# Experts' rows: value rows of the first token block gathered beside the next key rows, head pair by head pair

## The chip, the cores and the metric

One core of a Trainium2 chip runs the whole kernel. The metric is the device time of one execution in microseconds (us). The core has five engines with queues of their own: TensorE (PE, matmuls; its weight loads are PEld), VectorE (DVE), ScalarE (ACT), GpSimd (POOL) and SyncE (SP), and sixteen DMA engines that move data between the chip's memory and SBUF. Engines wait for each other only by semaphores.

## The reference, cut to what matters

The kernel computes one layer of a hybrid decoder: attention and a state-space mixer, cross-attention, then expert retrieval (PEER). It does so for 256 prompt tokens (two blocks of 128) and 8 sample tokens. Only the last part is touched. For each token there are 8 heads; each head picks 16 of 128 x 128 experts, so a token has 128 experts. An expert is one key row `u` and one value row `v`, 2048 floats (8 KB) each:

```python
q = (xb @ w_pq).reshape(PEER_BLOCK, PEER_HEADS, 2, half)
s1 = jnp.einsum('thd,kd->thk', q[:, :, 0], k1).astype(F32)
s2 = jnp.einsum('thd,kd->thk', q[:, :, 1], k2).astype(F32)
t1, i1 = lax.top_k(s1, PEER_TOPK)
t2, i2 = lax.top_k(s2, PEER_TOPK)
cand = (t1[..., :, None] + t2[..., None, :]).reshape(PEER_BLOCK, PEER_HEADS, PEER_TOPK * PEER_TOPK)
top, pos = lax.top_k(cand, PEER_TOPK)
eidx = jnp.take_along_axis(cidx, pos, axis=-1)
g = jax.nn.softmax(top, axis=-1)
u = u_tab[eidx]
v = v_tab[eidx]
a = jax.nn.gelu(jnp.einsum('thkd,td->thk', u, xb).astype(F32))
return jnp.einsum('thk,thkd->td', (g * a).astype(v.dtype), v)
```

## The kernel before, in words

**Queries and scores.** The query projection has 16 tiles (`pe_queries`); tiles 4q to 4q+3 hold heads 2q and 2q+1. ScalarE copies each tile out (`act_queries`). For block 0 the key scores of quarter q (a pair of heads) are four small products (`pe_key_scores`), placed one tile behind the quarter's last: after the fifth, ninth and thirteenth tile, and after the last.

**Retrieval.** VectorE does it by quarters, in three pieces: `dve_keys` (the two top-16 lists), `dve_candidates` (the top 16 of 256 sums) and `dve_experts` (the expert numbers, written to the index list `EIX`). There are four quarters for block 0, four for block 1, and one retrieval for the samples (`LAST`). Semaphore `tk` counts the steps.

**Slots and gathers.** Eight slots of 1 MB in SBUF: four in the weights' ring, two in `m_t`, two in `mk_t`. One gather is an indirect DMA from POOL (L1907) that fetches one row of 8 KB for each of 128 tokens, one expert of each. POOL issues gathers strictly in turn; before each it waits until the slot's last user is done: `peer_used` counts VectorE's uses, `v_used` TensorE's.

**Key rows** are multiplied with the token's input and summed by one VectorE instruction (a dot: L1991, L1999, L2008). **Value rows** are summed by TensorE (`pe_weighted`, L2040): the row of one slot times a diagonal matrix of the 128 tokens' weights, eight matmul records for four banks. ScalarE makes the diagonals (`act_diagonals`, L2026), four at a time. The weights of a value row are softmax times gelu of the dot; so a value row can be summed only after its own dot, the softmax and the gelu.

**Order.** Block 0: the first 16 key rows go through four slots only, while the ring still holds query weights, and lie between the four retrievals of block 0; the other 112 go through all eight slots one after the other (singles). Then the softmax weights of all 128 experts, and one gelu over all 128 dots. After that come pairs: slot 2j takes a key row of block 1 (VectorE), slot 2j+1 a value row of block 0 (TensorE). A group is four pairs, numbered from 0; groups 0 to 31 pair all of block 1's keys with all of block 0's values, and block 1's retrieval lies between their dots. Groups 32 to 35 hold the samples' 8 key and 8 value rows beside values of block 1, and the last 14 groups are values on both sides: 56 are summed on VectorE (`dve_paired_sums`), the rest on TensorE.

**The samples' experts.** The samples' retrieval runs on 64 partitions (8 heads x 8 tokens). `pe_samples_experts` turns its numbers and weights into one column per slot by eight small matmuls; it stands in TensorE's program between the value rows of groups 25 and 26 and waits for the samples' weights, which VectorE makes after the dots of group 24.

**What sets the order** is the program of each engine, written out by hand at the end of the kernel (`@block.tensor`, `@block.scalar`, `@block.vector`); no planner is involved.

## Time and profile before

| what | value |
|---|---|
| times of three runs | 2650.17, 2651.91, 2649.76 us (median 2650.17) |
| profiled execution, span from first to last instruction | 2649.8 us |
| its own time outside the span | not given apart; the runs' median is 0.4 above the span |
| TensorE, VectorE, ScalarE, POOL busy | 1998.2, 1320.3, 290.8, 1010.2 us |
| gathers (software queue) | 582.35 MB, 53.5% of the 16 DMA engines' span |
| chain that ended last | PE 50%, DMA 33%, VectorE 7%, issue 6% |

The page also cuts the span into 40 slices of 66 us. Each digit is a busy share in tenths (9 is 90% or more); the line of GB/s is what the DMA engines moved. The experts' stage begins around slice 19; from slice 21 on the line stands at 410 to 425 GB/s. The timeline of an engine lists its instructions with start, length, line, operation, tile and, in brackets, the idle time before and what ended it.

### The profile page before, as it was taken

Reading aid. Unit: us, or ns where it says so; the run is one execution under the profiler, and the core shown is the slowest. Engines: PE = TensorE matmul, PEld = TensorE weight load, DVE = VectorE, ACT = ScalarE, POOL = GpSimd, SP = SyncE. Lnnn points to the kernel's source line nnn. Section 1 sums busy time; section 2 is a strip of 40 time slices with the busy share of each in tenths; the row PEclk is TensorE's granted clock in tenths of the full one; section 3 lists DMA queues with packets and bytes.
Section 4 is the critical chain, followed back from the end, with each engine's and each line's share of the span. In section 5 each row is a group of like instructions: output and inputs, shape, how many; then the busy total and the mean of one; then the engine's idle time right before and its main releaser. Section 6 shows DMA issues by size and latency. Waiting matters only on the chain.

```text
span 2649.8 us, 23042 instructions
## 1 busy us (share of the span) xinstructions
PE 1998.2 (75%) x7591; PEld 1263.1 (48%) x7591; DVE 1320.3 (50%) x2263; ACT 290.8 (11%) x735; POOL 1010.2 (38%) x1039
## 2 busy tenths in 40 slices
PE   8999999779999998899920001777777777777776
PEld 6887777555668785488820000222222222222222
DVE  4103556647431102013799998556555454545444
ACT  1001111124310001002010000000000010111000
POOL 2004666544200000000348878454454454445442
PEclk9999999779999999899965555999999999999999
DMA  8443333133334448743879999999999999999997
GB/s 343 141 148 136 112 105 118 69 122 88 96 127 155 147 142 316 287 142 128 318 271 421 424 424 410 424 425 425 424 424 425 424 425 425 424 424 424 425 424 311
DMA packets 107288, 757.97 MB, mean 286 GB/s; under 512 B 12952, under 2 KB 12984, under 8 KB 17800
## 3 DMA queue, kind: packets, MB, share of 16 engines
q0 software_dynamic: 82720, 582.35, 53.5%
q1 hardware_dynamic: 24496, 174.71, 18.2%
q8 instruction: 39, 0.64, 0.1%
q14 instruction: 33, 0.27, 0.0%
HBM read 748.72 MB, written 12.48 MB: 287 GB/s over the span
## 4 chain that ended last, share of the span: by engine, by line
PE 50%; DMA 33%; DVE 7%; issue 6%; POOL 2%; ACT 1%; POOLq 0%; DVEq 0%; SPq 0%; ACTq 0%
PE bank L337 15%; DMA sb_mk_t<-in_peer_v,sb_z_t 15%; DMA sb_m_t<-in_peer_v,sb_z_t 11%; PE bank L2040 7%; PE bank L326 5%; PE bank L672 4%; PE bank L665 4%; PE bank L1681 4%; DVE sb_ring L1999 2%; DMA sb_mk_t<-in_peer_u,sb_z_t 2%; DMA sb_ring<-in_peer_u,sb_z_t 1%; PE bank L548 1%; DMA sb_ring<-in_w_z 1%; PE bank L613 1%; PE bank L1205 1%
## 5 line engine op out<-in xcount | busy, mean ns | idle before, releaser
L2040 PE MATMUL bank<-sb_ring,sb_con 128*128 128x512 f32 x800 | 373.5, 611 | 422.5 <-DMA sb_ring<-in_peer_v,sb_z_t 418.6
L2040 PEld LDWEIGHTS bank<-sb_ring,sb_con 128*128 128x128 f32 x800 | 145.6, 192 | 649.3 <-issue 463.0
L1907 POOL DMA_INDIRECT sb_ring<-in_peer_u,sb_z_t x124 | 198.1, 1597 | 89.8 <-issue 25.4
L2040 PE MATMUL bank<-sb_mk_t,sb_con 128*128 128x512 f32 x400 | 184.7, 604 | 61.9 <-DMA sb_mk_t<-in_peer_v,sb_z_t 61.9
L2040 PE MATMUL bank<-sb_m_t,sb_con 128*128 128x512 f32 x400 | 186.4, 609 | 58.2 <-DMA sb_m_t<-in_peer_v,sb_z_t 58.2
L337 PE MATMUL bank<-sb_x_t,sb_ring 128*128 128x264 f32 x1024 | 228.2, 386 | 0.0
L1907 POOL DMA_INDIRECT sb_ring<-in_peer_v,sb_z_t x132 | 143.2, 1085 | 193.7 <-PE bank L2040 165.7
L337 PEld LDWEIGHTS bank<-sb_x_t,sb_ring 128*128 128x128 f32 x1024 | 194.6, 190 | 33.3
L2008 DVE SCALAR_TENSOR_TENSOR sb_ring<-sb_ring,sb_y_t 128x2048 f32<-128x2048 f32 x64 | 146.5, 2294 | 112.3 <-DMA sb_ring<-in_peer_u,sb_z_t 111.2
L337 PE MATMUL bank<-sb_y_t,sb_ring 128*128 128x264 f32 x768 | 171.2, 386 | 0.0
L2026 ACT ACTIVATE sb_con<-sb_con,sb_h_t 128x128 f32<-128x128 f32 x196 | 77.8, 401 | 840.1 <-PE bank L2040 839.4
L337 PEld LDWEIGHTS bank<-sb_y_t,sb_ring 128*128 128x128 f32 x768 | 145.9, 190 | 25.0
L2040 PEld LDWEIGHTS bank<-sb_mk_t,sb_con 128*128 128x128 f32 x400 | 71.9, 189 | 174.5 <-ACT sb_con L2026 89.8
L2040 PEld LDWEIGHTS bank<-sb_m_t,sb_con 128*128 128x128 f32 x400 | 72.5, 191 | 171.8 <-issue 82.7
L1913 POOL COPY sb_z_t<-sb_z_t 128x8 int32<-128x8 int32 x4 | 0.8, 199 | 392.4 <-DVE sb_z_t L1826 389.6
L1999 DVE SCALAR_TENSOR_TENSOR sb_ring<-sb_ring,sb_y_t 128x2048 f32<-128x2048 f32 x56 | 125.3, 2288 | 1.3 <-DMA sb_ring<-in_peer_u,sb_z_t 0.9
L1907 POOL DMA_INDIRECT sb_mk_t<-in_peer_v,sb_z_t x66 | 74.3, 1126 | 126.6 <-PE bank L2040 113.3
L389 DVE TENSOR_TENSOR sb_h_t<-sb_h_t,bank 128x264 f32 x32 | 13.7, 427 | 215.1 <-PE bank L337 136.1
L665 PE MATMUL bank<-sb_m_t,sb_ring 128*128 128x256 f32 x512 | 116.4, 386 | 3.9 <-DMA sb_ring<-in_w_xk 3.9
L672 PE MATMUL bank<-sb_ring,sb_m_t 128*128 128x256 f32 x512 | 119.0, 392 | 0.0
L1907 POOL DMA_INDIRECT sb_m_t<-in_peer_u,sb_z_t x70 | 98.2, 1403 | 53.0 <-DVE sb_m_t L1991 32.9
L1907 POOL DMA_INDIRECT sb_m_t<-in_peer_v,sb_z_t x66 | 71.3, 1081 | 123.1 <-PE bank L2040 112.4
(439 smaller groups left out, 3081.0 us busy)
## 6 DMA issues: line engine op xcount, KB each, us to landing
sb_ring<-in_w_z SPq DMA_DIRECT2D x28, 1024.0 KB, 4.9
...
```

Of the source, the lines that this page charges most:

```text
L326: mm = pe.matmul(bank[k % 4][:, 0:src.shape[2]], lhsT=R[:, s, t, :], rhs=src[:, t, :], start=(t == 0), stop=(t == kts - 1))
L337: mm = pe.matmul(bank[k][:, 0:src.shape[2]], lhsT=R[:, s, t, :], rhs=src[:, t, :], start=(t == 0), stop=(t == kts - 1))
L548: mm = pe.matmul(bank[4 + part][:, 0:NT], lhsT=BT[32 * jj:32 * jj + 32, part, q, :], rhs=Z[32 * jj:32 * jj + 32, U0 + q, :], start=True, s ...
L613: mm = pe.matmul(bank[6][32 * jj:32 * jj + 32, 0:TP], lhsT=CT[:, part, j, :], rhs=h[j % 2], start=(part == 0), stop=(part == 1), tile_posi ...
L665: mm = pe.matmul(bank[n % 4][:, 0:TP], lhsT=R[:, s, t, :], rhs=M[:, t, :], start=(t == 0), stop=(t == KT - 1))
L672: mm = pe.matmul(bank[n % 4][:, 0:TP], lhsT=M[:, t, b * P:(b + 1) * P], rhs=R[:, s:s + 2, t, :], start=(t == 0), stop=(t == KT - 1))
L1681: mm = pe.matmul(bank[n % 4][:, 0:NT], lhsT=R[:, s, t, :], rhs=X[:, t, :], start=(t == 0), stop=(t == KT - 1))
L1907: pool.indirect_dma_start(SLOT[slot], None, A[table], bass.IndirectOffsetOnAxis(IXS[half][:, k:k + 1], 0))\
L1999: dve.scalar_tensor_tensor(out=SLOT[k], in0=SLOT[k], scalar=1.0, in1=XN[0], op0=ALU.mult, op1=ALU.mult, accum_out=ACTV[:, bass.ds(i * NSLO ...
L2008: dve.scalar_tensor_tensor(out=SLOT[k], in0=SLOT[k], scalar=1.0, in1=XN[1], op0=ALU.mult, op1=ALU.mult, accum_out=ACTV[:, bass.ds(i * 4 + ...
L2026: act.activation(DIAG[j], ident, ACT.Copy, scale=WGT[blk][:, bass.ds(i * 4 + (j + col), 1)])\
L2040: mm = pe.matmul(bank[b0 + q][:, :], lhsT=DIAG[j], rhs=SLOT[k][:, q * 512:(q + 1) * 512], start=start, stop=stop)
```

## The change

Block 0's value rows no longer wait for all of block 0's key rows. Softmax, gelu and weights are done by quarters (32 experts, a pair of heads) for both blocks. The first 40 key rows (`LEAD`) are gathered alone, 24 of them through the four early slots; from then on key row 40 + n is paired with value row n, through block 0 into block 1. Groups 0 to 53 are such pairs, 54 to 57 hold the samples' rows, 58 to 60 are values on both sides: 12 on VectorE, and 244 of the 256 value rows on TensorE.

VectorE's program: first retrieval, 12 dots, second retrieval, 16 dots, the first weights, 8 dots, the first product of weights and gelu, 4 dots; then each later retrieval in its three pieces between the dots of eight groups, with the weights and the product of the quarter before. The samples' weights come after the dots of group 50, and `pe_samples_experts` stands between the value rows of groups 49 and 50. ScalarE waits for quarter p's product before the diagonals of group 8p - 1; the last of these waits, before group 55, is for a product that VectorE makes after the samples' eight dots (groups 54 and 55).

The key scores of quarter 0 are placed behind the fourth tile instead of the fifth. Scratch of the last normalisation of block 0 and two banks of the samples' experts change places.

```diff
+        SCORES_AFTER = (3, 8, 12, 15)
...
-                if n == 4:
+                if n == 3:
                     pe.wait_ge(S("hn_act"), 12)
                     pe.wait_ge(S("ld_keys"), 16)
-                if n >= 4 and n % 4 == 0:
-                    pe.wait_ge(S("evac"), base + n)
-                    pe_key_scores(pe, 0, n // 4 - 1, 3 + n // 4)
...
+                if n in SCORES_AFTER:
+                    q = SCORES_AFTER.index(n)
+                    pe.wait_ge(S("evac"), base + 4 * q + 4)
+                    pe_key_scores(pe, 0, q, 4 + q)
...
         def pe_samples_experts(pe):
             pe.wait_ge(S("ex_act"), 4)
             pe.wait_ge(S("tk"), RETRIEVAL[LAST][3] + marks(1)[2] - 1)
-            pe.wait_ge(S("wt"), 9)
+            pe.wait_ge(S("wt_s"), 3)
+            pe.wait_ge(S("v_out"), 4)
...
+        EARLY, LEAD = 24, 40
+        N_DVE = 12
+        PAIRED = 2 * SLOTS - LEAD
+        ALL = PAIRED + 2 * PH + N_DVE
...
+        SAMPLES_Q, LAST_Q = PAIRED // 4, (PAIRED + 2 * PH) // 4
...
+            def pairs_at(q, half, table):
+
+                for j in range(4):
+                    pool.wait_ge(S("peer_used"), LEAD + 4 * q + j - 3)
+                    gather(table, half, j, 2 * j)
+                    pool.wait_ge(S("v_used"), 4 * q + j - 3)
+                    gather("peer_v", half, 4 + j, 2 * j + 1)
+
+            def first_pairs():
+
+                half = indices(0, 0, EIX[0][:, LEAD:LEAD + 4], EIX[0][:, 0:4])
+                for j in range(4):
+                    pool.wait_ge(S("peer_used"), LEAD - NSLOT + 2 * j + 1)
+                    gather("peer_u", half, j, 2 * j)
+                    pool.wait_ge(S("peer_used"), LEAD - NSLOT + 2 * j + 2)
+                    gather("peer_v", half, 4 + j, 2 * j + 1)
+
+            def paired(lo, hi):
+
+                u, v = (LEAD + 8 * lo) // SLOTS, 8 * lo // SLOTS
+                with pool.Fori(lo, hi) as i:
+                    for step in range(2):
+                        half = indices(i, step, EIX[u][:, bass.ds(i * 8 + (LEAD + 4 * step - u * SLOTS), 4)],
+                                       EIX[v][:, bass.ds(i * 8 + (4 * step - v * SLOTS), 4)])
+                        pairs(half, "peer_u")
...
+            single(EARLY)
+            pool.wait_ge(S("tk"), RETRIEVAL[1][3] + marks(2)[2])
+            single(EARLY + NSLOT)
+            first_pairs()
...
-            pe_weighted_loop(pe, 4, first + 1, PAIRS // 4 + 1)
+            pe_weighted_loop(pe, 4, first + 1, 50)
+            pe_samples_experts(pe)
+            pe_weighted_loop(pe, 4, 50, LAST_Q + 1)
             pe_samples_sums(pe)
...
             act_queries(act)
             act_samples_expand(act)
             act_keys(act, 1)
-            act_softmax(act, 0)
+            act_softmax(act, 1)
...
+            act_diagonals(act, 47, 49)
+            act_softmax(act, LAST)
+            act_diagonals(act, 49, 55)
+            act_gelu(act, 7)
+            act.wait_ge(S("wgt"), 8)
+            act_diagonals(act, 55, 57)
+            act_gelu(act, LAST)
...
             dve_retrieve(dve, 0)
-            dve_early_dots(dve, 0, 4)
+            dve_dots(dve, 0, 12)
             dve_retrieve(dve, 1)
...
+            dve_dots(dve, 12, 28)
             dve_weights(dve, 0)
...
+            dve_dots(dve, 28, 36)
             dve_gelu(dve, 0)
...
+            dve_dots(dve, 36, LEAD)
+
+            for part in range(2, 2 * PARTS):
+                at = 8 * part - 16
+                dve_keys(dve, part)
+                dve_paired_dots(dve, at, at + 1)
+                dve_candidates(dve, part)
+                dve_paired_dots(dve, at + 1, at + 3)
+                dve_experts(dve, part)
...
+                    dve_paired_dots(dve, at + 3, at + 5)
+                dve_weights(dve, part - 1)
+                dve_paired_dots(dve, at + 5, at + 6)
...
+                dve_paired_dots(dve, at + 6, at + 7)
+                dve_gelu(dve, part - 1)
+                dve_paired_dots(dve, at + 7, at + 8)
             dve_keys(dve, LAST)
...
+            dve_paired_dots(dve, 50, 51)
+            dve_weights(dve, LAST)
+            dve_paired_dots(dve, 51, 52)
             dve_samples_experts(dve)
...
+            dve_paired_dots(dve, 53, SAMPLES_Q)
             dve_samples_dots(dve)
-            dve_add_sums(dve, 0)
-            dve_gelu(dve, 2)
+            dve_gelu(dve, LAST - 1)
+            dve_gelu(dve, LAST)
             dve_samples_sums(dve)
```

## Rows read from the trace of the kernel before

**Rows 1.** Busy us per engine in stretches; then TensorE clock, DMA share, GB/s.

```profile
1264.00:1310.00 46.00, 46.00 (x213) 39.40 (x212) 33.50 (x90) 2.94 (x7) 7.96 (x10) 1.00 0.86 343
...
1364.00:1377.00 13.00, 0.00 (x0) 0.00 (x0) 12.38 (x22) 1.86 (x3) 2.91 (x2) 0.50 0.03 7
...
1377.00:1630.00 253.00, 0.00 (x0) 0.00 (x0) 249.38 (x278) 0.00 (x0) 210.04 (x116) 0.50 1.01 420
...
1630.00:1650.00 20.00, 5.06 (x6) 2.19 (x7) 15.10 (x15) 1.59 (x5) 17.56 (x12) 0.50 0.95 376
...
1650.00:2634.00 984.00, 739.20 (x1603) 287.38 (x1601) 523.94 (x587) 87.07 (x209) 464.55 (x488) 1.00 1.01 423
```

**Rows 2.** Timeline of TensorE: start, us, line, operation, count, idle before.

```profile
1644.94 9.96 PE L2040 MATMUL bank<-sb_ring,sb_con 128*128 128x512 f32 x16 [297.43 <-DMA sb_ring<-in_peer_v,sb_z_t]
...
1659.71 3.70 PE L2040 MATMUL bank<-sb_mk_t,sb_con 128*128 128x512 f32 x8 [1.24 <-DMA sb_mk_t<-in_peer_v,sb_z_t]
...
2117.05 3.69 PE L2040 MATMUL bank<-sb_mk_t,sb_con 128*128 128x512 f32 x8 [1.29 <-DMA sb_mk_t<-in_peer_v,sb_z_t]
...
2284.99 3.70 PE L2040 MATMUL bank<-sb_ring,sb_con 128*128 128x512 f32 x8 [1.23 <-DMA sb_ring<-in_peer_v,sb_z_t]
...
2366.51 5.39 PE L2040 MATMUL bank<-sb_ring,sb_con 128*128 128x512 f32 x8 [3.60 <-DMA sb_ring<-in_peer_v,sb_z_t]
```

**Rows 3.** Timeline of POOL: three gather issues.

```profile
1270.86 1.00 POOL L1907 DMA_INDIRECT sb_m_t<-in_peer_u,sb_z_t  x1 [0.27 <-POOL sb_z_t L1913]
...
1310.01 2.27 POOL L1907 DMA_INDIRECT sb_m_t<-in_peer_u,sb_z_t  x1 [17.82 <-DVE sb_m_t L1991]
...
2269.73 1.14 POOL L1907 DMA_INDIRECT sb_ring<-in_peer_v,sb_z_t  x1 [2.54 <-PE bank L2040]
```

**Rows 4.** Timeline of VectorE at the start of the experts.

```profile
1253.99 0.87 DVE L1750 MAX8 sb_h_t<-sb_h_t 128x8 f32<-128x128 f32 x4 [26.39 <-ACT sb_h_t L1708]
...
1276.54 2.29 DVE L1991 SCALAR_TENSOR_TENSOR sb_m_t<-sb_m_t,sb_y_t 128x2048 f32<-128x2048 f32 x1 [6.21 <-DMA sb_m_t<-in_peer_u,sb_z_t]
...
1284.78 2.29 DVE L1991 SCALAR_TENSOR_TENSOR sb_mk_t<-sb_mk_t,sb_y_t 128x2048 f32<-128x2048 f32 x1 [2.75 <-DMA sb_mk_t<-in_peer_u,sb_z_t]
...
1290.71 0.87 DVE L1750 MAX8 sb_h_t<-sb_h_t 128x8 f32<-128x128 f32 x4
...
1306.94 2.28 DVE L1991 SCALAR_TENSOR_TENSOR sb_m_t<-sb_m_t,sb_y_t 128x2048 f32<-128x2048 f32 x1
...
1316.78 2.29 DVE L1991 SCALAR_TENSOR_TENSOR sb_m_t<-sb_m_t,sb_y_t 128x2048 f32<-128x2048 f32 x1 [0.91 <-DMA sb_m_t<-in_peer_u,sb_z_t]
...
1326.96 2.29 DVE L1991 SCALAR_TENSOR_TENSOR sb_mk_t<-sb_mk_t,sb_y_t 128x2048 f32<-128x2048 f32 x1 [1.31 <-DMA sb_mk_t<-in_peer_u,sb_z_t]
```

**Rows 5.** Timeline of ScalarE: copies of the fourth and sixteenth query tile.

```profile
1245.35 0.39 ACT L1697 ACTIVATE sb_z_t<-bank 128x264 f32<-128x264 f32 x1 [6.73 <-PE bank L1681]
...
1333.47 0.39 ACT L1697 ACTIVATE sb_z_t<-bank 128x264 f32<-128x264 f32 x1 [6.73 <-PE bank L1681]
```

**Rows 6.** Timeline of TensorE: key scores of quarters 0 and 3.

```profile
1252.27 1.05 PE L1668 MATMUL bank<-sb_z_t 128*128 128x128 f32 x8
...
1333.92 4.73 PE L1668 MATMUL bank<-sb_z_t 128*128 128x128 f32 x40 [0.48 <-ACT sb_z_t L1697]
```

**Rows 7.** DMA queues in 1280:1300: packets, MB, share of 16 engines.

```profile
q0 software_dynamic: 762, 5.60, 66.5%
```

**Rows 8.** Timeline of VectorE at the samples' weights.

```profile
2134.33 2.29 DVE L2008 SCALAR_TENSOR_TENSOR sb_mk_t<-sb_mk_t,sb_y_t 128x2048 f32<-128x2048 f32 x1 [2.63 <-DMA sb_mk_t<-in_peer_u,sb_z_t]
...
2141.78 0.18 DVE L1840 TENSOR_TENSOR sb_h_t<-sb_h_t,sb_z_t 64x16 f32<-64x16 f32 x1
```

**Rows 9.** Page, costliest groups: a value row's diagonal on ScalarE.

```profile
L2026 ACT ACTIVATE sb_con<-sb_con,sb_h_t 128x128 f32<-128x128 f32 x196 | 77.8, 401 | 840.1 <-PE bank L2040 839.4
```

**Rows 10.** A stretch of the cross-attention, columns as in rows 1.

```profile
1064.00:1068.00 4.00, 2.63 (x12) 0.40 (x16) 0.00 (x0) 0.00 (x0) 0.00 (x0) 0.50 1.01 424
```

**Rows 11.** TensorE alone after the first value rows: busy, clock, DMA, GB/s.

```profile
1650.00:1652.00 2.00, 2.00 (x5) 0.83 1.01 426
```

More of the change, by code:

```diff
@@ L1908, in gather, with single, indices, pairs @@
                     .then_inc(S(f"slot{slot}"), 16)
-            def single(table, g, index, early=False):
+            def single(g):
                 half = g // NSLOT % 2
-                pool.tensor_copy(IXS[half], index).then_inc(S("ixs"), 1)
+                pool.tensor_copy(IXS[half], EIX[0][:, g:g + NSLOT]).then_inc(S("ixs"), 1)
                 pool.wait_ge(S("ixs"), g // NSLOT + 1)
                 for k in range(NSLOT):
-                    if early and g + k >= 4:
-                        pool.wait_ge(S("peer_used"), g + k - 3)
-                    elif not early and (g > EARLY or k >= 4):
-                        pool.wait_ge(S("peer_used"), g + k + 1 - NSLOT)
-                    gather(table, half, k, 4 + k % 4 if early else k)
-            def indices(half, i, for_dve, for_pe):
+                    if g < EARLY:
+                        if g + k >= 4:
+                            pool.wait_ge(S("peer_used"), g + k - 3)
+                    elif g + k >= EARLY + 4:
+                        pool.wait_ge(S("peer_used"), g + k - 7)
+                    gather("peer_u", half, k, single_slot(g + k))
+            def indices(i, step, for_dve, for_pe):
+                half = (LEAD // NSLOT + step) % 2
                 pool.tensor_copy(IXS[half][:, 0:4], for_dve).then_inc(S("ixs"), 1)
                 pool.tensor_copy(IXS[half][:, 4:8], for_pe).then_inc(S("ixs"), 1)
-                pool.wait_ge(S("ixs"), i * 4 + (SLOTS // NSLOT + 2 * half + 2))
-            def pairs(half, tables):
+                pool.wait_ge(S("ixs"), i * 4 + (LEAD // NSLOT + 2 * step + 2))
+                return half
+            def pairs(half, table):
                 for j in range(4):
@@ L1940, in pool_gathers @@
             for g in range(0, EARLY, NSLOT):
[L1941 removed]
+                single(g)
             pool.wait_ge(S("tile"), tiles_before["pq"] + 16)
[L1943 to L1954 removed]
@@ L1975, in pool_gathers @@
+            paired(11, 15)
+            pool.wait_ge(S("tk"), RETRIEVAL[5][3] + marks(2)[2])
+            paired(15, 16)
+            paired(16, 19)
+            pool.wait_ge(S("tk"), RETRIEVAL[6][3] + marks(2)[2])
+            paired(19, 23)
+            pool.wait_ge(S("tk"), RETRIEVAL[7][3] + marks(2)[2])
+            paired(23, PAIRED // 8)
             pool.wait_ge(S("ex_dve"), 4)
             for n, table in enumerate(("peer_u", "peer_v")):
-                for half in range(2):
-                    i, c = SLOTS // 8 + n, N_DVE + 8 * n + 4 * half
-                    indices(half, i, EXS[:, 4 * half:4 * half + 4], EIX[1][:, c:c + 4])
-                    pairs(half, (table, "peer_v"))
@@ L1981, in pool_gathers @@
-            with pool.Fori(PAIRS // 8, ALL // 8) as i:
-                for half in range(2):
-                    c = 4 * half - PAIRS
-                    indices(half, i, EIX[1][:, bass.ds(i * 8 + c, 4)], EIX[1][:, bass.ds(i * 8 + (c + SLOTS - N_DVE), 4)])
-                    pairs(half, ("peer_v", "peer_v"))
-        def dve_early_dots(dve, lo, hi):
+                for step in range(2):
+                    i, c = PAIRED // 8 + n, PAIRED - SLOTS + 8 * n + 4 * step
+                    half = indices(i, step, EXS[:, 4 * step:4 * step + 4], EIX[1][:, c:c + 4])
+                    pairs_at(SAMPLES_Q + 2 * n + step, half, table)
@@ L1988, in dve_early_dots, with dve_dots @@
+            for q in range(LAST_Q, ALL // 4):
+                i, step = q // 2, q % 2
+                c = 4 * q - SLOTS
+                half = indices(i, step, EIX[1][:, c:c + 4], EIX[1][:, c + N_DVE:c + N_DVE + 4])
+                pairs_at(q, half, "peer_v")
+        def dve_dots(dve, lo, hi):
             for g in range(lo, hi):
-                k = 4 + g % 4
-                dve.wait_ge(S(f"slot{k}"), 16 * (g // 4 + 1))
+                k = single_slot(g)
+                n = g // 4 + 1 if g < EARLY else (g - EARLY) // NSLOT + 1 + (EARLY // 4 if k >= 4 else 0)
+                dve.wait_ge(S(f"slot{k}"), 16 * n)
@@ L1991, in dve_early_dots @@
                 dve.scalar_tensor_tensor(out=SLOT[k], in0=SLOT[k], scalar=1.0, in1=XN[0], op0=ALU.mult, op1=ALU.mult,
                                          accum_out=ACTV[:, g:g + 1]).then_inc(S("peer_used"), 1)
-        def dve_dots(dve, lo, hi):
-            with dve.Fori(lo, hi) as i:
-                for k in range(NSLOT):
-                    dve.wait_ge(S(f"slot{k}"), i * 16 + landed(0, k))
-                    dve.scalar_tensor_tensor(out=SLOT[k], in0=SLOT[k], scalar=1.0, in1=XN[0], op0=ALU.mult, op1=ALU.mult,
-                                             accum_out=ACTV[:, bass.ds(i * NSLOT + k, 1)]).then_inc(S("peer_used"), 1)
@@ L2002, in dve_paired_dots @@
         def dve_paired_dots(dve, lo, hi):
+            blk = lo // FIRST_Q1 if lo < 2 * FIRST_Q1 else 1
             with dve.Fori(lo, hi) as i:
```

234 lines of the change are left out of this document (110 added, 124 removed).

## The prediction

> **What bounds the kernel now.** I read the busy tenths and the GB/s line of the page first, then cut the experts' stage into stretches [rows 1]. The reader is to see two things. From 1377 to the end the DMA share is 1.01 at 420 to 423 GB/s: every gather of 128 rows x 8 KB (1.049 MB) takes its share of a full pipe, and nothing else can make the end earlier. Before that the pipe is not full: 343 GB/s to 1310, and in 1364:1377 next to nothing (7 GB/s), because VectorE is busy with retrieval (12.4 of 13 us) and no index list is ready. So the change can win only unfilled pipe before 1377, and lose only pipe that it empties later.
>
> Pace of the full pipe: the matmuls of value row 3 of group 0 start at 1659.71 and those of row 1 of group 32 at 2284.99 [rows 2]. That is 126 pairs, 252 gathers, 2.481 us each. The first of these starts stands for gather number 136 (128 keys, 8 in pairs). How far the queue runs ahead: an issue that ended at 2270.87 fed the start at 2284.99, 14.1 us later [rows 2, 3]. With the pipe empty it took 4.5 and 4.7 us (issues ended at 1312.28 and 1271.86, dots began at 1316.78 and 1276.54) [rows 3, 4]. So an issue may come 14.1 - 4.6 = 9.5 us late for nothing; each further us is lost pipe.
>
> **The change, step by step. The gain.**
> Scores: TensorE now waits for the fourth tile's copy at 1245.35 [rows 5]; at the last tile that same wait put the scores 0.45 us behind the copy's start (1333.47, 1333.92) [rows 5, 6]. Scores at 1252.27 gave a VectorE start of 1253.99, 1.72 later [rows 4, 6]. New start: 1245.35 + 0.45 + 1.72 = 1247.5, 6.5 us earlier; the first dot moves from 1276.54 to 1270.1. The half us that TensorE waits moves its later tiles back by as much; the first gather that needs the last tile's ring is due 20 us after it. That gathers slow the weight loads longer is hidden by the loads' lead: TensorE was busy 46.00 of 46 us under both streams [rows 1].
> Twelve dots instead of four: while the last query weights stream, gathers moved 5.60 MB in 20 us [rows 7], 3.74 us each. Eleven more: 41.2, and a dot of 2.2, to 1313.5.
> The second retrieval, 1290.71 to 1306.94 [rows 4], costs 16.2: 1329.7. Only four slots are open, so the pipe runs dry here still. The next gather is used 9.8 after the dots begin (1306.94 to 1316.78): 1339.5. Three more at the spacing that followed then, 3.39 (1316.78 to 1326.96), and eight at 2.481: gather 28 at 1369.6.
> From there the pipe is full: two retrievals of 16.2 no longer stand ahead of it, they lie between dots that need 2.2 us per two gathers. 108 gathers to number 136: 268.0. The switch from singles to pairs cost 20 us at 376 instead of 423 GB/s [rows 1], 2.2 us, and comes again. Number 136 at 1639.8 instead of 1659.7: **19.9 us won**. What is late next is the pipe itself.
> Bounds: the first two spacings under the weight stream were 4.12 on average (1276.54 to 1284.78), and the best that few gathers showed without that stream is the 3.39 [rows 4]; eleven of them make the gain 15.7 or 23.8. I take 3.74, a mean over 20 us of both streams.
>
> **The loss.** Two new waits of TensorE sit one group earlier relative to VectorE than their like in the kernel before.
> First, the samples' experts: TensorE goes there after group 49 and waits for the samples' weights, which VectorE computes after the dots of group 50. The rows before show where the two stand: TensorE had finished the values of group 23 at 2120.74 [rows 2]; the last dot of group 24 ended at 2136.62 [rows 8]. Three small operations of 0.18 [rows 8] with their gaps (0.6) and a few tenths on TensorE: the first value row of the group, due at 2122.0, starts at about 2137.6, 15.6 late. TensorE has stood still for over 16 us, and so starts at the low clock: after the long wait before 1644.94 the first two rows took 9.96 instead of 2 x 3.70 [rows 2], 2.6 more. The slot comes free 18.2 late. Behind it on POOL's queue stands every later gather, key rows too, for pairs are issued in turn. 18.2 - 9.5 = **8.7 us of empty pipe**.
> Second, the diagonals of group 55: ScalarE waits for the eighth weights-by-gelu product, which VectorE makes after all eight sample dots, those of groups 54 and 55. One small product and a diagonal of 0.40 [rows 9] replace the three operations; the same delay within 0.2: **8.7 us** again.
> Bounds of each: nothing, if the queue holds more than I read; 6.1, if the clock does not fall; 11.4, if the refilled pipe starts with three spacings of 3.39 instead of 2.481 (2.7 more). I take 8.7, nearest to the rows.
> The other seven products wait for dots of the group before, not of the same; they leave some 4 us of slack and cost nothing.
>
> Costed at nothing: nine Exp and nine Gelu calls instead of three each, with table loads; ScalarE stands waiting for TensorE 840 us of the pairs' time [rows 9], and without that cover a call of under 2 us still lies within the 9.5. The eight softmax divisions (0.6 each) and the retrieval pieces, none above 6 us, lie beside the pairs, where VectorE works 524 of 984 us [rows 1]. 44 value rows go from VectorE to TensorE at 3.70 per 4.96 [rows 2]; the pipe paces both. Banks and scratch tiles change places only. The tail after the last gather stays.
>
> **Sum.** -19.9 + 8.7 + 8.7 = -2.5. The profiled execution spans 2649.8, 0.4 under the median of the runs: 2647.3 there, **2647.7** as a median.
>
> **A rule against the change.** The issue that fell beside a dot took POOL 2.27, the one with VectorE idle 1.00 [rows 3], and the spacing just after it was 3.39. The Trainium skill (SBUF — State Buffer, SBUF: two separate sides) says that some VectorE operations lock GpSimd out of a shared port, so that it can't write descriptors and the DMA engines wait. A lock through each dot of 2.2, an issue of 1.00 behind it, would make 3.2 us per gather, and gathers 28 to 40 would lose 12 x 0.7 = 9 us. In 1377:1630, with VectorE 98.6% busy, the pipe stayed at 420 GB/s, so by the rows they lose nothing.
>
> **The rivals.**
> *The queue covers a wait* (faster). For: TensorE was once idle 3.60 and then took 5.39 for a row [rows 2], and the share over 1650:2634 is still 1.01. Against: that delay is under 9.5, these are 18. One wait covered: 2639; both: 2630.
> *The clock stays low after each wait* (slower). TensorE at the low level needs 7.4 per row against 4.96 for two gathers, so it becomes the bound until the clock is back. If all four waiting rows run so, a wait costs 8.7 + 1.1 + 3 x 2.44 = 17.1, the sum is +14.3: 2664. It decides once two rows run slow (12.6 per wait). For: in the cross-attention TensorE worked 2.63 of 4 us at 0.50 [rows 10], with transfers between bursts. Against: after 1644.94 the level was back in 1650:1652, mean 0.83 [rows 11]. The Trainium skill (TensorE: Matmul & The Clock Gate, HAM oscillation) has it that waits for DMA between short bursts throttle the engine anew each time; the cross-attention bears that out, the pairs with their 3.70 do not.
> *POOL paces the first gathers* (the early pairing doesn't fill the pipe). If all eleven after the second retrieval come at 3.39, the gain is 19.9 - 8 x 0.91 = 12.6: 2655. For: the spacing above. Against: at full queue VectorE was as busy and the pace was 2.48.
>
> **How the numbers follow.** No change means within 0.2%, 5.3 us, about what a measurement here can tell. My forecast 0.42, own range 2641 to 2655 (0.04 of it faster, 0.33 same, 0.05 slower); covered waits 0.34, all faster (one 0.22, both 0.12); low clock 0.14, slower; POOL's pace 0.10 (0.07 same, 0.03 slower). Faster 0.38, same 0.40, slower 0.22. The range 2634 to 2660 leaves out both waits covered and the low clock's upper end, and takes in the bounds of the other terms that don't fall together.
>
> **What would show it.** Right: VectorE's first MAX8 near 1247.5; DMA share 1.01 from about 1365 on with no stretch like 1364:1377 after it; number 136 (value row 3 of group 11) near 1640; then two holes of some 9 us in the DMA share, each under a TensorE idle of 16 us, near 2415 and 2525, and a granted clock that falls behind each. Wrong: no hole, or one; a hole of over 13 with rows of 7.4; or a dry pipe still at 1380, which would refute the gain.

## The result, and the profile after

The changed kernel takes 2656.51 us (median of 20 runs, 2651.00 to 2666.07), the kernel before 2651.13 (20 runs, 2645.41 to 2656.79): ratio 1.0019, 95% interval 1.0010 to 1.0028. It is slower by about 5 us; 2647.7 and a small gain were forecast. The profiled execution spans 2656.5 us against 2649.8; as a whole it took 2658.53, 2.0 above the median of the runs, so its rows lie a little further behind than the medians.

The start of the experts' stage, VectorE's timeline of the changed kernel (start, length, line, operation, tiles; in brackets idle time before and what ended it). These answer to [rows 4]:

```profile
1248.70 0.88 DVE L1752 MAX8 sb_h_t<-sb_h_t 128x8 f32<-128x128 f32 x4 [20.02 <-ACT sb_h_t L1710]
...
1271.97 2.29 DVE L2022 SCALAR_TENSOR_TENSOR sb_m_t<-sb_m_t,sb_y_t 128x2048 f32<-128x2048 f32 x1 [6.94 <-DMA sb_m_t<-in_peer_u,sb_z_t]
...
1317.30 0.87 DVE L1752 MAX8 sb_h_t<-sb_h_t 128x8 f32<-128x128 f32 x4
...
1333.53 2.28 DVE L2022 SCALAR_TENSOR_TENSOR sb_m_t<-sb_m_t,sb_y_t 128x2048 f32<-128x2048 f32 x1
...
1343.74 2.29 DVE L2022 SCALAR_TENSOR_TENSOR sb_m_t<-sb_m_t,sb_y_t 128x2048 f32<-128x2048 f32 x1 [1.28 <-DMA sb_m_t<-in_peer_u,sb_z_t]
...
1375.37 2.29 DVE L2022 SCALAR_TENSOR_TENSOR sb_ring<-sb_ring,sb_y_t 128x2048 f32<-128x2048 f32 x1 [0.17 <-DMA sb_ring<-in_peer_u,sb_z_t]
...
1407.73 2.29 DVE L2022 SCALAR_TENSOR_TENSOR sb_mk_t<-sb_mk_t,sb_y_t 128x2048 f32<-128x2048 f32 x1 [0.15 <-DMA sb_mk_t<-in_peer_u,sb_z_t]
```

In order: first retrieval, first dot, second retrieval (after twelve dots), the first of the four dots whose rows had landed meanwhile, the dot of the first gather issued after it (number 17), and those of gathers 28 and 40. The same stretch in windows (busy us of PE, PEld, DVE, ACT, POOL, then granted clock, DMA share, GB/s):

```profile
1310.00:1320.00 10.00, 10.00 (x51) 8.67 (x50) 7.18 (x22) 0.99 (x2) 4.82 (x4) 1.00 1.01 423
1320.00:1330.00 10.00, 10.00 (x47) 8.54 (x46) 9.48 (x41) 0.78 (x2) 0.00 (x0) 1.00 0.56 232
1330.00:1340.00 10.00, 9.52 (x62) 8.42 (x61) 9.79 (x12) 1.19 (x3) 3.08 (x2) 1.00 0.08 13
...
1350.00:1360.00 10.00, 0.00 (x0) 0.00 (x0) 7.08 (x9) 1.05 (x1) 8.48 (x6) 0.50 0.90 352
1360.00:1370.00 10.00, 0.00 (x0) 0.00 (x0) 8.80 (x7) 0.00 (x0) 9.09 (x4) 0.50 0.98 365
...
1380.00:1390.00 10.00, 0.00 (x0) 0.00 (x0) 8.56 (x9) 0.23 (x1) 8.51 (x6) 0.50 0.94 358
...
1420.00:2400.00 980.00, 733.46 (x1576) 285.50 (x1575) 552.72 (x802) 100.94 (x228) 463.69 (x493) 0.99 1.01 424
```

Two things are to be seen: the pipe is nearly empty from about 1325 to 1340, and from 1350 to 1410 it moves 352 to 420 GB/s while GpSimd (the last of the five engines) is busy 8.5 to 9.1 of 10 us. From 1420 it is full; the forecast had it full from about 1365. Then come two holes; first the changed kernel's windows, then TensorE's timeline and GpSimd's issues around them:

```profile
2415.00:2420.00 5.00, 0.00 (x0) 0.00 (x0) 2.37 (x3) 0.00 (x0) 1.15 (x1) 0.50 1.01 423
2420.00:2425.00 5.00, 0.00 (x0) 0.00 (x0) 2.43 (x3) 0.00 (x0) 0.00 (x0) 0.50 0.21 88
2425.00:2430.00 5.00, 4.15 (x13) 2.24 (x14) 2.75 (x7) 0.00 (x0) 0.00 (x0) 0.56 0.04 15
2430.00:2435.00 5.00, 5.00 (x13) 2.25 (x12) 0.07 (x2) 0.40 (x1) 1.88 (x2) 1.00 0.19 39
...
2535.00:2540.00 5.00, 5.00 (x9) 1.97 (x8) 0.00 (x0) 0.18 (x1) 0.05 (x1) 0.64 0.00 0
```

```profile
1646.57 3.69 PE L2068 MATMUL bank<-sb_mk_t,sb_con 128*128 128x512 f32 x8 [1.27 <-DMA sb_mk_t<-in_peer_v,sb_z_t]
...
2405.72 3.69 PE L2068 MATMUL bank<-sb_mk_t,sb_con 128*128 128x512 f32 x8 [1.27 <-DMA sb_mk_t<-in_peer_v,sb_z_t]
2425.85 0.60 PE L1874 MATMUL bank<-sb_h_t,sb_con 64*64 64x8 f32 x8 [16.44 <-DVE sb_h_t L1844]
...
2513.05 3.69 PE L2068 MATMUL bank<-sb_mk_t,sb_con 128*128 128x512 f32 x8 [1.27 <-DMA sb_mk_t<-in_peer_v,sb_z_t]
2533.38 9.73 PE L2068 MATMUL bank<-sb_ring,sb_con 128*128 128x512 f32 x16 [16.63 <-ACT sb_con L2054]
```

```profile
2432.36 0.94 POOL L1919 DMA_INDIRECT sb_ring<-in_peer_v,sb_z_t  x1 [16.21 <-PE bank L2068]
...
...
2539.95 0.94 POOL L1919 DMA_INDIRECT sb_ring<-in_peer_v,sb_z_t  x1 [19.85 <-PE bank L2068]
```

TensorE waits 16.44 us for the samples' weights and 16.63 for the diagonals of group 55; behind it GpSimd waits 16.21 and 19.85 for the slot; the pipe runs dry under each.

Where the time went is read from the starts of value row 3 of each group (slot `mk_t`) at the same gather number in both kernels:

| gather number | after | before | difference |
|---|---|---|---|
| 136 | 1646.57 | 1659.71 | -13.1 |
| 440, ahead of the first hole | 2405.72 | 2416.88 | -11.2 |
| 456, behind it | 2453.75 | 2456.71 | -3.0 |
| 480, ahead of the second | 2513.05 | 2515.97 | -2.9 |
| 504, behind it | 2581.53 | 2575.22 | +6.3 |
| 528, the last | 2641.02 | 2634.35 | +6.7 |

So 13.1 us are won where 19.9 were forecast, 2 go bit by bit, and the two holes take the rest and more. One execution of each kernel is compared here. Counted from an event ahead of the change, ScalarE's copy of the fourth query tile (1245.35 before, 1246.37 after), number 136 comes 14.2 us earlier.

### The profile page after: what moved, and what is told of

The parts are those of the page before. It is cut to its first block, busy times and chain, and to the rows that moved or that the text cites. A ratio compares the mean times of both kernels' runs of the same rounds, so it can differ in the third digit from the quotient of the medians.

```text
span 2656.5 us, 23586 instructions
## 1 busy us (share of the span) xinstructions
PE 2166.7 (82%) x7943; PEld 1330.1 (50%) x7943; DVE 1226.3 (46%) x2243; ACT 326.5 (12%) x804; POOL 945.5 (36%) x1050
## 4 chain that ended last, share of the span: by engine, by line
PE 48%; DMA 37%; DVE 5%; POOL 4%; issue 4%; ACT 1%; POOLq 0%; SPq 0%; DVEq 0%; ACTq 0%
DMA sb_m_t<-in_peer_v,sb_z_t 27%; PE bank L337 15%; PE bank L2068 8%; DMA sb_mk_t<-in_peer_u,sb_z_t 6%; PE bank L326 6%; PE bank L672 4%; PE bank L665 4%; POOL sb_ring L1919 2%; DMA sb_mk_t<-in_peer_v,sb_z_t 2%; PE bank L548 1%; PE bank L613 1%; PE bank L1205 1%; PE bank L1683 1%; DMA sb_ring<-in_mem_v 1%; POOL sb_m_t L1919 1%
## 5 line engine op out<-in xcount | busy, mean ns | idle before, releaser
L2068 PE MATMUL bank<-sb_ring,sb_con 128*128 128x512 f32 x976 | 461.9, 619 | 225.3 <-DMA sb_ring<-in_peer_v,sb_z_t 207.4
L2068 PEld LDWEIGHTS bank<-sb_ring,sb_con 128*128 128x128 f32 x976 | 181.2, 195 | 504.5 <-issue 296.9
L2032 DVE SCALAR_TENSOR_TENSOR sb_ring<-sb_ring,sb_y_t 128x2048 f32<-128x2048 f32 x108 | 247.0, 2291 | 191.0 <-DMA sb_ring<-in_peer_u,sb_z_t 189.3
L2068 PE MATMUL bank<-sb_mk_t,sb_con 128*128 128x512 f32 x488 | 225.2, 604 | 74.5 <-DMA sb_mk_t<-in_peer_v,sb_z_t 74.5
L2068 PE MATMUL bank<-sb_m_t,sb_con 128*128 128x512 f32 x488 | 225.1, 604 | 64.3 <-DMA sb_m_t<-in_peer_v,sb_z_t 64.3
L337 PE MATMUL bank<-sb_x_t,sb_ring 128*128 128x264 f32 x1024 | 228.2, 386 | 0.0
L2054 ACT ACTIVATE sb_con<-sb_con,sb_h_t 128x128 f32<-128x128 f32 x240 | 94.6, 401 | 1079.6 <-PE bank L2068 971.7
L2032 DVE SCALAR_TENSOR_TENSOR sb_mk_t<-sb_mk_t,sb_y_t 128x2048 f32<-128x2048 f32 x54 | 123.8, 2293 | 141.7 <-DMA sb_mk_t<-in_peer_u,sb_z_t 141.7
L2032 DVE SCALAR_TENSOR_TENSOR sb_m_t<-sb_m_t,sb_y_t 128x2048 f32<-128x2048 f32 x54 | 123.8, 2293 | 138.1 <-DMA sb_m_t<-in_peer_u,sb_z_t 138.1
L1919 POOL DMA_INDIRECT sb_ring<-in_peer_u,sb_z_t x120 | 159.1, 1326 | 76.4 <-POOL sb_z_t L1939 36.8
L1683 PE MATMUL bank<-sb_x_t,sb_ring 128*128 128x264 f32 x512 | 114.6, 386 | 0.0
```

Of the source, the lines that this page charges most:

```text
L337: mm = pe.matmul(bank[k][:, 0:src.shape[2]], lhsT=R[:, s, t, :], rhs=src[:, t, :], start=(t == 0), stop=(t == kts - 1))
L1683: mm = pe.matmul(bank[n % 4][:, 0:NT], lhsT=R[:, s, t, :], rhs=X[:, t, :], start=(t == 0), stop=(t == KT - 1))
L1919: pool.indirect_dma_start(SLOT[slot], None, A[table], bass.IndirectOffsetOnAxis(IXS[half][:, k:k + 1], 0))\
L2032: dve.scalar_tensor_tensor(out=SLOT[k], in0=SLOT[k], scalar=1.0, in1=XN[blk], op0=ALU.mult, op1=ALU.mult, accum_out=ACTV[:, bass.ds(i * 4 ...
L2054: act.activation(DIAG[j], ident, ACT.Copy, scale=WGT[blk][:, bass.ds(i * 4 + (j + col - blk * SLOTS), 1)])\
L2068: mm = pe.matmul(bank[b0 + q][:, :], lhsT=DIAG[j], rhs=SLOT[k][:, q * 512:(q + 1) * 512], start=start, stop=stop)
```

## The experiments

Each line of measurement gives the median, that of the kernel before on the same chip beside it, and their ratio with its 95% interval; run nine is a single execution with its profile, and is read by its rows alone.

**One: the samples' experts one group later.**

```diff
-            pe_weighted_loop(pe, 4, first + 1, 50)
+            pe_weighted_loop(pe, 4, first + 1, 51)
             pe_samples_experts(pe)
-            pe_weighted_loop(pe, 4, 50, LAST_Q + 1)
+            pe_weighted_loop(pe, 4, 51, LAST_Q + 1)
```

> One number changes: TensorE goes to the samples' experts after group 50 instead of after group 49, so that the samples' weights, which VectorE makes after the dots of group 50, are there when it comes. Theory A (the two waits of TensorE are what eats the gain): in the trace of the changed kernel its value rows stood 11.16 us ahead of the kernel before at gather number 440 and 2.96 ahead at number 456, so the first wait cost 8.2 us; without it the time is 8.2 below the changed kernel, 2648.3, ratio to the kernel before 0.999, TensorE's idle before the samples' experts is under 3 us, and the row of number 456 lies some 11 us ahead of before. Rival B (the pipe is emptied, but the backlog is made good elsewhere, or the loss lies in the changed pace of all rows): the time falls by less than 3 us.

Measured: 2648.93 against 2650.81, ratio 0.9989 (0.9978 to 1.0001). TensorE's timeline of this kernel has no wait left there, and the windows no hole:

```profile
2421.48 3.70 PE L2068 MATMUL bank<-sb_mk_t,sb_con 128*128 128x512 f32 x8 [1.25 <-DMA sb_mk_t<-in_peer_v,sb_z_t]
2425.11 0.40 PE L1874 MATMUL bank<-sb_h_t,sb_con 64*64 64x8 f32 x8
```

```profile
2400.00:2420.00 20.00, 15.04 (x34) 5.76 (x32) 12.91 (x21) 1.61 (x4) 11.09 (x10) 1.00 1.01 425
2420.00:2440.00 20.00, 15.35 (x41) 6.07 (x40) 9.83 (x12) 1.61 (x4) 8.04 (x10) 1.00 1.01 424
```

The ratio falls by 0.0030, some 8 us: Theory A. The row of number 456 stood 15.5 ahead of before, more than the expected 11, because this execution began the whole stage 3.7 us earlier (first MAX8 at 1244.99).

**Two: the eighth product behind four sample dots, not eight.**

```diff
             for k in range(PH):
                 slot = k % 4 * 2
+                if k == 4:
+                    dve_gelu(dve, LAST - 1)
...
             dve_samples_dots(dve)
-            dve_gelu(dve, LAST - 1)
```

> VectorE makes the eighth product of weights and gelu after the samples' first four dots (group 54) instead of after all eight (groups 54 and 55); nothing else changes. Theory A: the second wait cost 9.2 us (value rows 2.92 ahead of before at gather number 480, 6.31 behind at number 504), so the time is 9.2 below the changed kernel, 2647.3, ratio to before 0.9985, and the stretch of empty pipe near 2534 to 2541 is gone. Rival B: less than 3 us, because the end is set by the samples' own chain (their gelu, sums and output) and not by the pipe.

Measured: 2651.46 against 2650.81, ratio 1.0006 (0.9997 to 1.0015): by the ratios 3.4 us below the changed kernel, where 9.2 were expected. The time alone would leave the two theories undecided. The profile does not: the hole is gone (window below), and the last row stands 0.4 us ahead of before instead of 6.7 behind, 7.1 better, although this execution reached number 136 2.3 us later than the changed kernel's did. Between run one and run three, which differ by this same edit, the ratios fall by 0.0027, 7 us.

```profile
2520.00:2540.00 20.00, 14.83 (x33) 5.80 (x33) 7.54 (x8) 1.71 (x5) 10.41 (x12) 1.00 1.01 424
```

**Three: both edits.**

> Both edits of the two runs before together. Theory A: the losses lie apart in time and add: 17.4 below the changed kernel, 2639.1, ratio to before 0.9955; the DMA share is 1.01 from 1420 to the end, and the last value row stands some 10.7 us ahead of before. Rival B: the pace of the full pipe was the bound all along and the two together bring less than 5 us. If the two don't add (a wait removed lets the next grow), between 9 and 14.

Measured: 2642.55 against 2650.81, ratio 0.9962 (0.9947 to 0.9977); 15 us below the changed kernel by the ratios (0.0057 x 2651), between the 17.4 of Theory A and the 14 of the third case. Up to number 504 the two losses add. From there to number 528 the value rows took 60.9 us here and 59.1 to 59.5 in the kernel before, the changed kernel and runs one and two: some 1.4 us go there only when both waits are gone, and no run says why. The last row stands 9.3 us ahead of before, not 10.7. This kernel and the changed one are the same program but for the two edits, so their rows give the cleanest size of each hole: the changed kernel's value row lies 0.5 us ahead of this one's at number 440, 8.1 behind at 456, 8.1 at 480, 17.0 at 496. **8.6 and 8.9 us.**

**Four: the score placement undone.**

```diff
-        SCORES_AFTER = (3, 8, 12, 15)
+        SCORES_AFTER = (4, 8, 12, 15)
```

> One part of the change undone: the key scores of quarter 0 stand behind the fifth tile again; all else is as in the changed kernel. Theory A (the early start is handed on to the end almost whole): the first retrieval starts 5.3 us later (1254.0 instead of 1248.7), the twelve dots under the weight stream come a little closer together once the weights are in, and the time is 4 to 5.5 above the changed kernel, 2661, ratio to before 1.004. Rival (the dots are paced by the end of the query weights, so the early start only waits longer there): within 1.5 us of the changed kernel.

Measured: 2663.04 against 2650.81, ratio 1.0044 (1.0031 to 1.0056): 6.6 us above the changed kernel, a little more than expected, with intervals that leave some 4 us either way. First MAX8 at 1255.33 and number 136 at 1651.28 are 6.6 and 4.7 later than in the changed kernel. Counted from the copy of the fourth tile (1246.69 here, 1246.37 there), first MAX8 comes after 8.64 us instead of 2.33, and number 136 after 404.6 us; the changed kernel and runs one, two, three and nine, whose program is the same up to there, took 397.5 to 403.0, on average 400.2. So the 6.3 us are handed on for the most part (4.4 by these rows); the rival falls, and that they arrive whole isn't shown.

**Five: the second retrieval in pieces** (with both edits of three).

```diff
-            dve_dots(dve, 0, 12)
-            dve_retrieve(dve, 1)
-            dve_dots(dve, 12, 28)
+            dve_dots(dve, 0, 4)
+            dve_keys(dve, 1)
+            dve_dots(dve, 4, 8)
+            dve_candidates(dve, 1)
+            dve_dots(dve, 8, 12)
+            dve_experts(dve, 1)
+            dve_dots(dve, 12, 28)
```

> The kernel without the two waits (e3_both_waits_gone), and in it the second retrieval cut into its three pieces: they lie between the early dots (4 dots, key lists, 4 dots, candidates, 4 dots, expert numbers) instead of behind all twelve. Theory A (the gain fell short where the four open slots stand full while VectorE retrieves): in the changed kernel the DMA share was 0.56 in 1320:1330 and 0.08 in 1330:1340, 13.6 us of empty pipe; VectorE worked only about 26 of the 43 us of the twelve dots, so pieces of 5 to 6 us fit there under four slots that land every 3.9 us. Some 10 us are won: 2632.5, ratio to before 0.9925. Rival B (until the ring opens near 1335 the query weights and the four slots set the pace, and the pieces only delay the dots): within 3 us of e3, 2640 to 2645.

Measured: 2632.72 against 2653.19, ratio 0.9919 (0.9905 to 0.9932). Its windows:

```profile
1320.00:1330.00 10.00, 10.00 (x47) 8.54 (x46) 9.79 (x12) 0.78 (x2) 2.77 (x2) 1.00 0.63 252
1330.00:1340.00 10.00, 9.52 (x62) 8.42 (x61) 8.03 (x9) 1.19 (x3) 8.78 (x5) 1.00 0.98 384
1340.00:1350.00 10.00, 5.17 (x16) 2.36 (x15) 8.85 (x9) 4.79 (x11) 9.12 (x5) 0.70 0.99 384
1350.00:1360.00 10.00, 0.00 (x0) 0.00 (x0) 6.58 (x6) 1.00 (x1) 8.78 (x5) 0.50 0.78 297
```

The empty stretch 1330:1340 is filled, and number 136 comes at 1637.65 instead of 1647.09 in run three, with first MAX8 at 1248.66 and 1249.31: 9 us. Theory A. The pipe is not full all through: it moved 252 GB/s in 1320:1330 and 297 in 1350:1360.

**Six: the score placement alone, in the kernel before** (its loop places quarter 0 behind the fourth tile, the others where they were).

> The kernel before with one part of the change alone: the key scores of quarter 0 behind the fourth tile. Theory A (the start is handed on only through the early pairing): in the kernel before four dots follow the first retrieval, then the second one holds VectorE from 1290.7 on; a start 5.3 earlier moves that whole sequence, but third and fourth quarter wait for the scores of later tiles, whose places are not moved (the third retrieval began with dots behind the last tile at 1333), so a part is lost: 2 to 5 us are won, ratio 0.9985. Rival B (the start is handed on whole): 6.5 us, ratio 0.9975. Rival C: nothing, since the pace is set by the last tiles.

Measured: 2650.05 against 2653.19, ratio 0.9988 (0.9976 to 0.9999), 3 us. First MAX8 4.4 us earlier than in the kernel before, the third retrieval 1.3, number 136 1.6 (1658.08). This execution came 1.9 us later to the fourth tile (copied at 1247.26 instead of 1245.35); counted from that copy the three are 6.3, 3.2 and 3.5 us earlier. By the rows Theory A: half of an earlier start is lost on the way to the third retrieval. The interval by itself hardly decides; the 0.9975 of B and the 1 of C lie just outside.

**Seven: waits of five sizes in TensorE's program** (on run three).

```diff
+            for q, n in ((10, 2), (18, 3), (26, 4)):
+                pe_weighted_loop(pe, 0, lo, q)
+                pe.wait_ge(S("peer_used"), LEAD + 4 * q + n)
+                lo = q
...
+            pe.wait_ge(S("peer_used"), LEAD + 4 * 34 + 5)
...
+            for k in range(15):
+                pe.matmul(bank[2][:, :], lhsT=ident, rhs=XN[1][:, 0:512], start=True, stop=True)
+            pe.wait_ge(S("peer_used"), LEAD + 4 * 42 + 4)
```

> The kernel without the two waits, with five waits put into TensorE's program 80 us apart: before the value rows of groups 10, 18, 26 and 34 it waits for the dots of the same group up to the second, third, fourth, and fourth plus one of the next; before group 42 for the fourth again, but there it does 15 matmuls that nothing reads ahead of the wait, which end some 2 us before it is released. First rows late by 4.7, 9.7, 14.6, 19.5 and 14.6 us. Theory A (the queue covers 9.5 us and the low clock costs 2.6): the row numbers of a later group, against the kernel without the waits, lie later by 0, 1 to 3, 8 to 9, 12 to 14 and, with the engine kept at work, 5 to 6: 28 together, 2670. Rival B (no cover: what is late is lost): 5, 10, 15 to 17, 20 to 22, 15: 66 together, 2708. Rival C (the clock doesn't matter, the fifth costs as much as the third).

Measured: 2680.22 against 2653.19. VectorE's dots behind each wait, against the same dots of run three, lie later by 0.2, 4.1, 9.3, 17.8 and 8.8 us: 40 together. Rival B (66 together) falls; Theory A (28 together) is right in the first and third, 1 low in the second, 4 low in the fourth and 3 low in the fifth, which cost nearly as much as the third, as rival C had it. GpSimd's issues behind the five waits:

```profile
1624.62 0.94 POOL L1919 DMA_INDIRECT sb_ring<-in_peer_v,sb_z_t  x1 [9.11 <-PE bank L2068]
...
1788.65 1.33 POOL L1919 DMA_INDIRECT sb_ring<-in_peer_v,sb_z_t  x1 [13.81 <-PE bank L2068]
...
1955.84 2.06 POOL L1919 DMA_INDIRECT sb_ring<-in_peer_v,sb_z_t  x1 [18.82 <-PE bank L2068]
...
2132.34 0.93 POOL L1919 DMA_INDIRECT sb_ring<-in_peer_v,sb_z_t  x1 [27.78 <-PE bank L2068]
...
2303.20 2.48 POOL L1919 DMA_INDIRECT sb_ring<-in_peer_v,sb_z_t  x1 [18.45 <-PE bank L2068]
```

Wait of GpSimd less what was lost: 8.9, 9.7, 9.5, 10.0, 9.7, nearly the same for a small wait and a large one. It is not yet the cover of the prediction, which counts how late an issue comes: at the same five gathers of run three GpSimd stood idle 1.8 us as well. Without these the issues came 7.3, 12.0, 17.0, 26.0 and 16.7 us late, and the cover is 7.1, 7.9, 7.7, 8.2 and 7.9, not 9.5. The fourth went wrong by its lateness. The fifth doesn't decide on the clock: 15 matmuls left 3.38 us of idle, and the clock fell all the same, once the rows had begun, to the lower of its two levels (0.50 of 2.4 GHz, 1.2; the granted clock is the last number but two):

```profile
2294.00:2296.00 2.00, 0.00 (x0) 0.00 (x0) 1.61 (x1) 0.00 (x0) 0.00 (x0) 1.00 1.06 442
...
2298.00:2300.00 2.00, 2.00 (x4) 0.84 (x3) 1.90 (x4) 0.00 (x0) 0.00 (x0) 0.56 0.03 12
...
2302.00:2304.00 2.00, 2.00 (x6) 0.80 (x6) 1.79 (x3) 0.40 (x1) 0.80 (x1) 1.00 0.00 0
```

**Eight: small dots 13 to 40** (on run three).

```diff
+                w = slice(0, D if g < 12 else 64)
-                dve.scalar_tensor_tensor(out=SLOT[k], in0=SLOT[k], scalar=1.0, in1=XN[0], ...
+                dve.scalar_tensor_tensor(out=SLOT[k][:, w], in0=SLOT[k][:, w], scalar=1.0, in1=XN[0][:, w], ...
```

> The kernel without the two waits, in which the dots 13 to 40 work on 64 of the 2048 columns, so that VectorE is nearly idle beside those gathers (their products are left out, all else stands). In the changed kernel GpSimd's issues took 2.1 to 3.0 us each from 1350 to 1404 and it was busy 8.5 to 9.1 of 10 us, with 352 to 420 GB/s moved. Theory A (VectorE's dots hold up GpSimd's issues, and these pace the first gathers): the issues take 0.94 to 1.0 us, the pipe stands at 420 GB/s from about 1345 on, and the value row of number 136 comes 6 to 8 us earlier. Rival B (the pipe is slow there because it has to refill over few slots, whatever the issue takes): issues shorter, but the 20 us behind 1345 stay under 380 GB/s and less than 3 us are won.

This kernel leaves out most of 28 dots, so its time is no time for the layer. Measured: 2631.31 against 2653.19, ratio 0.9923 (0.9906 to 0.9940). From first MAX8 (1243.16) to number 136 (1631.00) 387.8 us, 397.8 in run three: 10 us. GpSimd's issues in the changed kernel beside full dots, and in this one beside small ones:

```profile
1359.97 3.01 POOL L1919 DMA_INDIRECT sb_ring<-in_peer_u,sb_z_t  x1 [0.30 <-issue]
1363.29 2.14 POOL L1919 DMA_INDIRECT sb_ring<-in_peer_u,sb_z_t  x1 [0.30 <-issue]
```

```profile
1345.53 0.93 POOL L1919 DMA_INDIRECT sb_ring<-in_peer_u,sb_z_t  x1 [0.30 <-issue]
1346.76 0.94 POOL L1919 DMA_INDIRECT sb_ring<-in_peer_u,sb_z_t  x1 [0.30 <-issue]
```

The pipe stands at 421 to 430 GB/s in every 10 us from 1340 to 1400. Theory A. Of the 10 us, 3.5 lie between the dots of numbers 13 and 17 (6.6 us instead of 10.0 in run three), where four full dots are gone from VectorE, and 6.4 in the 23 gathers behind (57.3 instead of 63.7). A share of the 6.4 can come from slots that are free 2 us earlier, which this run doesn't part from the issues.

**Nine: equal waits, the clock kept up in two of three** (on run three; as in seven, with 18 matmuls).

> The kernel without the two waits, with three equal waits in TensorE's program (for the fourth dot of the same group): before group 26 as it is, before groups 18 and 42 with 18 matmuls ahead of it that nothing reads and that fill all of the wait but about 0.7 us (15 of them left 3.4 us of idle in the run before, and the clock fell all the same). Theory A (the low clock is part of a wait's price): the clock stays at 1.00, the first two rows take 7.4 instead of 9.2 us, and these two waits cost 1.3 to 2.6 us less than the one at group 26, which costs 8.4 to 9.3 again. Rival B (the first row's end is all that counts and the clock is no part of the price): all three within 0.5 us of each other.

Measured: 7.0 and 7.3 us with the matmuls (groups 18 and 42), 9.5 without (group 26). TensorE behind the first of the two waits with matmuls and behind the one without:

```profile
1784.16 7.13 PE L2068 MATMUL bank<-sb_ring,sb_con 128*128 128x512 f32 x16 [0.81 <-DVE sb_mk_t L2032]
...
1950.23 10.14 PE L2068 MATMUL bank<-sb_ring,sb_con 128*128 128x512 f32 x16 [16.22 <-DVE sb_mk_t L2032]
```

The clock stayed at 1.00 beside the matmuls, the two rows took 7.13 instead of 10.14, and the wait cost 2.2 to 2.5 us less. Theory A.

**Ten: the expert numbers behind 16 dots** (on run five).

> The kernel with the second retrieval in pieces, with the last piece (expert numbers) behind 16 dots instead of 12. In that kernel the share was 0.63 in 1320:1330, where the piece held VectorE with the four early slots full, and GpSimd was busy 8.8 to 9.1 of 10 us from 1330 to 1400. Theory A (GpSimd's issues beside VectorE's dots pace this stretch, so what is won at 1325 is waited for at 1345): within 2 us of 2632.7, ratio to before 0.991 to 0.993. Rival B (VectorE's place is what counts): the 3.7 us of empty pipe at 1325 are won, 2629, ratio 0.990. Rival C: the index lists for the ninth ring gather come late and 3 us are lost, ratio 0.993 to 0.994.

Measured: 2631.84 against 2651.35, ratio 0.9920 (0.9900 to 0.9940), no different from run five. That is the time of Theory A, but the interval holds the numbers of all three, and the rows don't show its mechanism:

```profile
1320.00:1330.00 10.00, 10.00 (x47) 8.54 (x46) 8.86 (x12) 0.39 (x1) 5.98 (x3) 1.00 0.92 368
1330.00:1340.00 10.00, 9.52 (x59) 7.73 (x58) 9.69 (x15) 1.19 (x3) 3.38 (x3) 1.00 0.69 269
```

The dry stretch of run five's 1320:1330 is mostly gone, but a new one stands in 1330:1340, while VectorE (9.69 of 10 us busy) makes the expert numbers. GpSimd is busy only 3.38 us there, so it doesn't set the pace; the dry stretch has moved with the piece. Runs three, five and ten beat both kernels, five and ten by most.

## Why the prediction was wrong, step by step

**The step that failed is "19.9 us won".** It measured 13.1. Its terms, forecast and measured:

| term | forecast | measured | short by |
|---|---|---|---|
| first MAX8 | 1247.5 | 1248.70 | 1.2 |
| from there to the first dot | 22.6 | 23.3 | 0.7 |
| twelve dots, first start to last end | 43.4 | 45.3 | 1.9 |
| second retrieval | 16.2 | 16.2 | 0 |
| restart, to the first new gather's dot | 9.8 | 10.2 | 0.4 |
| 23 gathers, to number 40 (11 to number 28, 12 at full pace, the dip of 2.2) | 62.0 | 64.0 | 2.0 |
| 96 gathers, to number 136 | 238.2 | 238.8 | 0.6 |

The 1.2 is mostly the execution's own: ScalarE's copy of the fourth tile, on which the scores wait, came at 1246.37 and not at 1245.35 as in [rows 5]. From first MAX8 to number 136 the five kernels of the same early program (changed, runs one to three and nine) took 397.9, 397.6, 400.7, 397.8 and 395.2 us, where 392.3 were forecast; so a shortfall of 3 to 8 us, 5.5 on average, is no accident of one profile, though its size in one is.

So no single term broke; six were short in the same direction, and each was a mean or a best row of a stage with other neighbours. I had put the bounds of the gain at 15.7 and 23.8 by varying one term, the spacing of the twelve dots, and had left all others fixed. The spacing itself was mis-sized for a plain reason: I took the gathers' share of the pipe under the weight stream from 20 us of the kernel before (66.5%, 3.74 us a gather); over the twelve dots of the changed kernel, 1275:1317, it was

```profile
q0 software_dynamic: 1542, 11.23, 63.6%
```

or 3.92 us a gather. Why the weights took more there was not tried.

The 2.4 us of the restart and the 23 gathers lie where GpSimd sets the pace. That was a rival, with 0.10, and its time came (2655) but not its price: it asked for eleven gathers at 3.39 us and they came at 2.88 (31.6 from number 17 to 28); the rest of the 6.8 is the start, the twelve dots and 0.6 at full pace. So the rival met the time by other terms than its own. My argument against it was that VectorE was as busy in 1377:1630 of the kernel before and the pipe stayed at 420 GB/s. That holds for a pipe that is full already. There most issues took 1.9 us, 2.2 from one to the next, like this one in the kernel before:

```profile
1380.76 1.91 POOL L1907 DMA_INDIRECT sb_ring<-in_peer_u,sb_z_t  x1 [0.30 <-issue]
```

That keeps step with one gather per 2.481 us, but leaves little to refill with. After a dry stretch the queue fills at GpSimd's pace: sixteen gathers with their index copies took from 1358.70 to 1400.63, 2.62 each, and the pipe moved 352 to 420 GB/s in the windows from 1350 to 1410. In run eight, with issues of 0.93 every 1.24 us, it was full at 1340, 12 us after the retrieval's end. Gathers 28 to 40, for which I had worked out a loss of 9 us by a full lock and then taken none, took 32.4 us, 2.6 more than at full pace; in runs one to three 32.7 to 32.9, in run nine 29.6, and beside the small dots of run eight 29.6. The rule of the Trainium skill that I set aside (SBUF — State Buffer, SBUF: two separate sides) is that some VectorE operations lock GpSimd out of a shared port. The longer issues beside full dots agree with it in sign; that a lock is what makes them long, no run shows.

**The early start** was right: 6.5 us forecast, 6.3 measured from the fourth tile's copy on (run four). **The dry stretch after twelve dots** was forecast and is there; I costed it and did not ask what would remove it. Run five gave 9 us for moving the three pieces.

**The two holes** were right: 8.7 us forecast for each, 8.6 and 8.9 measured. Of their parts the clock was right: 2.6 forecast, 2.2 to 2.5 in run nine. The cover of the queue was not: 9.5 forecast, 7.1 to 8.2 in run seven. In the holes themselves GpSimd's issue came 15.9 and 18.0 us late (16.21 and 19.85, less the 0.3 and 1.8 that it stood idle at these gathers in run three), where 18.2 was forecast for both; less what was lost, that leaves a cover of 7.3 and 9.1. So the 8.7 of the first hole is in part luck: the issue was 2.3 less late than I had it, and 2.2 less of that was covered. Both rivals on the waits are refuted: the queue covers neither, and the clock does not stay low. In the first hole it stood at 1.00 again in 2430:2435, and in the second only the first two rows (9.73) were slow, the next two took 3.60 each.

**Costed at nothing and not nothing:** 2 us between numbers 136 and 440. The changed kernel fetched 37 packets on one instruction queue instead of 33. In five windows of some 20 us in which its rows slipped by about 1 us against before, there was an instruction packet each time, and none in five windows between them. But not every packet goes with a slip: at 1693.5 and 2193.8 there was one as well, and the rows around them kept 19.75 us per eight gathers. No run took such a fetch away, so this stays a reading. What else I costed at nothing (calls of Exp and Gelu, the divisions, the retrieval pieces beside pairs, 44 more rows on TensorE) did cost nothing: the share is 1.01 from 1420 to 2400.

**The sum.** -13.1 + 2.0 + 8.6 + 8.9 is +6.4; the last row lies 6.7 behind. With 13.1 in the first term of my own sum, the forecast would have been +4.3, a little slower than the kernel before.
